# Accumulating expert chunks into the residual by DMA instead of a combine stage

## Chip, cores, metric

One core of one Trainium2 chip. The metric is the device time of one execution in microseconds (us), lower is better.

## What is computed

One decoder layer over 1024 tokens of width 1024, in float32: a mixing block (differential attention and a gated recurrence) with its residual, then a hierarchical mixture of experts with its residual, then a final norm. The part that the change touches, cut from the reference (each token goes to 2 of 32 experts):

```python
gates = pg_sel[:, None] * jax.nn.softmax(top_v, axis=-1)
...
def run_chunk(args):
    ct, cg, e = args
    xc = xpad[ct]
    hdn = jax.nn.silu(xc @ w_g[e]) * (xc @ w_u[e])
    return (hdn @ w_d[e]) * cg[:, None].astype(xc.dtype)
...
out = jnp.zeros((t + 1, d), xf.dtype).at[slot_tok].add(y.reshape(p, d))[:t]
...
x = x + hier_moe(hn, ...)
return rms_norm(x, final_norm_w)
```

## The kernel before

Six stages run one after the other, each a block with a barrier at its end: projection and recurrence, attention, mix_out, route, experts, combine.

mix_out writes the residual x2 to memory (x2_d, 1024 rows) and the normed rows twice (hn_d, two copies of 1024 rows, line 873), so that a row number can tell a token's first choice from its second.

route (from line 1085) picks each token's group and two experts on VectorE, counts the tokens of each expert with two products on TensorE, gives each of the 2048 pairs a slot, and finds with 16 products (line 1282) for each slot of each chunk of 128 the number of its entry: 47 columns, 32 chunks of one expert each and 15 for what overflows. An empty slot gets a number beyond the bounds. The gates are computed at its end (lines 1257 to 1263). SP loads the first experts' weights meanwhile.

experts (from line 1290) takes one chunk per expert, 32 of them, in a loop over pairs of steps. Every engine's order is written out by hand. Of each expert's weights, three loads of 2048 KB issued by SP (lines 1075 and 1081) into two buffers that stand in turn, ScalarE takes the rounded part (line 1338) and VectorE the rest (line 1342), in 12 units per expert; TensorE runs three products for each (lines 65, 67, 69): first gate and up (ps_gu), then down (ps_y). Pool gathers the chunk's rows (line 1363) into one of two buffers x_sb, and TensorE transposes them (line 1377). Two steps later VectorE copies the result to y_sb (line 1412), and Pool scatters the rows to y_d, which has a row for each of the 2048 pairs (line 1371). Pool's order in the loop is: gather of chunk n + 3, scatter of chunk n, and so on. Both indirect transfers leave out rows beyond the bounds. SP waits for each scatter's landing and then frees y_sb (await_y, lines 1415 and 1416), between the loads of gate and up and the load of down. A loop for more chunks (more_chunks) runs only if an expert has over 128 tokens; here each scatter stands 32 times in the trace, so it didn't run.

In step 31 SP also loads x2 whole into the second weight buffer (line 1461). combine (from line 1635) then loads y in 16 pieces and the final norm's weights; VectorE adds two products with the gates per tile of 128 tokens (lines 1693 and 1695), ScalarE squares, sums, takes the root and scales (lines 1708, 1709, 1717), Pool multiplies by the weights (line 1680), SP stores.

Of the kernel before, what the change touches and what calls it, by code (L numbers as in the profile page):

```python
# [5 lines left out]
P = 128  # L6
# [7 lines left out]
SEQ = 1024  # L14
# [779 lines left out]
def mix_out(nc, io, persist):  # L794
# [5 lines left out]
    with ExitStack() as ctx:  # L800
# [49 lines left out]
        def _(sp):  # L850
# [6 lines left out]
            def emit(a, b):  # L857
# [9 lines left out]
                if at := stage(a, b, 1):  # L867
                    n, half, par = at
                    sp.wait_ge(x2_ready, n + 1)
                    sp.dma_start(persist["x2_d"][span(n * P, P), :], x2_sb[:, par]).then_inc(x2_out[par], 16)  # L870
                    sp.wait_ge(hn_ready, n + 1)
                    for copy in range(2):
                        sp.dma_start(persist["hn_d"][copy][span(n * P, P), :], hn_sb[:, par]).then_inc(hn_out[par], 16)

            tile_steps(sp, emit)
            for par in range(2):
                sp.wait_ge(x2_out[par], 16 * (TT // 2))
                sp.wait_ge(hn_out[par], 32 * (TT // 2))
# [7 lines left out]
        def _(act):  # L886
# [4 lines left out]
            def emit(a, b):  # L891
# [13 lines left out]
                if at := stage(a, b, 0):  # L905
# [3 lines left out]
                    need(act, hn_out[par], half * 32)  # L909
# [175 lines left out]
def route(nc, io, persist):  # L1085
# [5 lines left out]
    logits, gates, extra = (persist[n] for n in ("logits", "gates", "extra"))  # L1091
    with ExitStack() as ctx:
# [37 lines left out]
        in_chunk = sb("in_chunk", [P, 2 * TT, CHUNKS])  # L1130
        found = sb("found", [P, 2, CHUNKS])
        ps = ctx.enter_context(nc.psum_tensor("ps_pos", [P, HALF], F32))
# [8 lines left out]
        found_sums = sem("found_sums")  # L1141
        dve_own = sem("dve_own4")
# [3 lines left out]
        def _(sp):  # L1146
# [4 lines left out]
            load_down(sp, io, persist, m, 1, 1)  # L1151

        @block.gpsimd
        def _(pool):
# [8 lines left out]
            pool.iota(entry[:, :], [[SEQ, 2], [P, TT]], base=1, channel_multiplier=1, **f).then_inc(set_up, 1)  # L1163
# [4 lines left out]
            pool.wait_ge(set_up, 10)  # L1168

            pool.affine_select(out=earlier[:, :], in_=ones[:, :], compare_op=ALU.is_gt, fill=0.0, base=0,  # L1170
                               pattern=[[1, P]], channel_multiplier=-1).then_inc(set_up, 1)

# [8 lines left out]
        def _(dve):  # L1181
# [34 lines left out]
            dve.sem_inc(counts_asked, 1)  # L1216
            dve.wait_ge(counted, 1)
# [3 lines left out]
            dve.wait_ge(set_up, 11)  # L1221
# [11 lines left out]
            for which in range(2):  # L1233
# [22 lines left out]
            dve.wait_ge(exp_given, 1)  # L1256
            link(dve.tensor_reduce(gsum[:, :], gexp[:, :, :], AX.X, ALU.add))
            link(dve.reciprocal(gsum[:, :], gsum[:, :]))
            dve.wait_ge(exp_given, 2)
            link(dve.tensor_scalar(diff[:, 2, :], diff[:, 1, :], 1.0, None, ALU.add))  # L1260
            link(dve.reciprocal(diff[:, 2, :], diff[:, 2, :]))
            link(dve.tensor_tensor(gates[:, 0, :], diff[:, 2, :], gsum[:, :], ALU.mult))
            link(dve.tensor_tensor(gates[:, 1, :], gates[:, 0, :], diff[:, 1, :], ALU.mult))

            dve.wait_ge(found_sums, 1)
            link(dve.tensor_scalar(found[:, 0, :], ps_e[:, 0:CHUNKS], 0.0, float(4 * SEQ), ALU.is_equal, ALU.mult))
            link(dve.tensor_tensor(found[:, 0, :], found[:, 0, :], ps_e[:, 0:CHUNKS], ALU.add))
            link(dve.tensor_scalar(found[:, 1, :], found[:, 0, :], -1.0, None, ALU.add))
            link(dve.tensor_copy(persist["entries"][:, :], found[:, 1, :]))

        @block.tensor
        def _(pe):
            pe.wait_ge(set_up, 11)
# [15 lines left out]
def experts(nc, io, persist):  # L1289
# [5 lines left out]
    entries, hn_d, y_d = (persist[n] for n in ("entries", "hn_d", "y_d"))  # L1295
    gu_raw, d_raw, m = (persist[n] for n in ("gu_raw", "d_raw", "main_sems"))
    hn_rows = hn_d.rearrange("c t d -> (c t) d")
    with ExitStack() as ctx:
# [19 lines left out]
        pool_seen = sem("pool_seen")  # L1318
        block = ctx.enter_context(nc.Block("experts"))
# [34 lines left out]

# [5 lines left out]
        def gather(pool, q, n, par, chunk):  # L1360
# [4 lines left out]
                                    bounds_check=2 * SEQ - 1, oob_is_err=False).then_inc(q.x_in[par], 16)  # L1365

        def scatter_y(pool, q, n, par, chunk):
# [416 lines left out]
```

## Time and profile before

| what | value |
|---|---|
| median of 3 runs | 1267.52 us (1262.85 to 1268.95) |
| span of the profiled execution | 1267.6 us |
| TensorE busy | 1076.4 us, 85% |
| VectorE busy | 864.6 us, 68% |
| ScalarE busy | 719.3 us, 57% |
| Pool busy | 176.1 us, 14% |
| DMA | 285.78 MB, mean 225 GB/s |
| DMA queue of SP (q1) | 268.30 MB, 60.1% of 16 engines |
| DMA queue of Pool (q0) | 17.06 MB, 3.6% of 16 engines |
| memory read, written | 255.97 MB, 33.55 MB |

The profiled execution's own time is its span. The shares are means over stages with different limits: the experts' stage runs from about 600 to 1216 us, the combine stage from there to the end. A share of the DMA engines of 1.00 means that all 16 were moving packets the whole time. A matmul counts as busy from its start to a modelled end, so a busy TensorE is read together with the pace of its chunks.

### The profile page before, as it was taken

How to read it: one execution, taken by the hardware profiler on the slowest of the kernel's cores; microseconds unless marked ns; L12 is line 12 of the kernel's file. 1: busy time of each engine (PE TensorE's matmuls, PEld its weight loads, DVE VectorE, ACT ScalarE, POOL GpSimd, SP SyncE). 2: the span in 40 equal slices, each digit the busy share in tenths (PEclk: the TensorE clock that was granted, in tenths of full speed). 3: DMA queues.
4: the chain of work that ended last, by engine and by line, in shares of the span. 5: the costliest groups of instructions: out<-in, count | busy, mean ns of one | idle time of the engine just before them, and what ended most of it. 6: DMA issues, size and time to landing. Idle time of an engine off the chain costs nothing. (4 is left out here: it accounts for less than half of the span.)

```text
span 1267.6 us, 15706 instructions
## 1 busy us (share of the span) xinstructions
PE 1076.4 (85%) x5045; PEld 875.5 (69%) x5045; DVE 864.6 (68%) x1100; ACT 719.3 (57%) x931; POOL 176.1 (14%) x176
## 2 busy tenths in 40 slices
PE   4999999965777799982699999999999999999900
PEld 3788767853666578872588888888888878787700
DVE  6200565314777763327599999999999989899836
ACT  6211555413766742220577777777777767777524
POOL 1000000010000000002112112211221124141316
PEclk7899999987988989985799999999999999999965
DMA  7111111022446364427489999999999999999574
GB/s 224 34 66 34 37 62 33 1 54 50 100 100 155 105 241 177 143 101 264 165 299 368 383 374 369 373 381 365 367 365 366 358 360 371 358 372 365 195 287 194
DMA packets 122658, 285.78 MB, mean 225 GB/s; under 512 B 11681, under 2 KB 22081, under 8 KB 122625
## 3 DMA queue, kind: packets, MB, share of 16 engines
q1 hardware_dynamic: 113280, 268.30, 60.1%
q0 software_dynamic: 9344, 17.06, 3.6%
q8 instruction: 18, 0.29, 0.1%
q14 instruction: 16, 0.12, 0.0%
HBM read 255.97 MB, written 33.55 MB: 228 GB/s over the span
## 5 line engine op out<-in xcount | busy, mean ns | idle before, releaser
L1338 ACT ACTIVATE w_hi<-qkvT 128x1024 fp32r<-128x1024 f32 x192 | 195.1, 1057 | 66.5 <-PE ps_gu L69 23.6
L1342 DVE TENSOR_TENSOR w_lo<-qkvT,w_hi 128x1024 fp32r<-128x1024 f32 x192 | 223.7, 1216 | 10.4 <-ACT w_hi L1338 10.2
L65 PE MATMUL ps_gu<-w_hi,x_hi 128*128 128x512 f32 x512 | 165.8, 405 | 9.0 <-DVE x_lo L1386 8.4
L67 PE MATMUL ps_gu<-w_lo,x_hi 128*128 128x512 f32 x512 | 162.2, 397 | 0.0
L69 PE MATMUL ps_gu<-w_hi,x_lo 128*128 128x512 f32 x512 | 162.2, 397 | 0.0
L1342 DVE TENSOR_TENSOR w_lo<-gate_up,w_hi 128x1024 fp32r<-128x1024 f32 x128 | 149.1, 1216 | 9.5 <-ACT w_hi L1338 9.5
L1338 ACT ACTIVATE w_hi<-gate_up 128x1024 fp32r<-128x1024 f32 x128 | 128.7, 1058 | 32.9 <-DMA gate_up<-in_w_exp_up 18.9
L65 PEld LDWEIGHTS ps_gu<-w_hi,x_hi 128*128 128x128 f32 x512 | 93.8, 190 | 33.0 <-DVE x_lo L1386 6.4
L69 PEld LDWEIGHTS ps_gu<-w_hi,x_lo 128*128 128x128 f32 x512 | 96.9, 189 | 24.0
L67 PEld LDWEIGHTS ps_gu<-w_lo,x_hi 128*128 128x128 f32 x512 | 96.7, 189 | 23.9
L65 PE MATMUL ps_proj<-hT_hi,w_hi 128*128 128x512 f32 x320 | 101.5, 399 | 0.0
L69 PE MATMUL ps_proj<-hT_hi,w_lo 128*128 128x512 f32 x320 | 99.4, 392 | 0.0
L67 PE MATMUL ps_proj<-hT_lo,w_hi 128*128 128x512 f32 x320 | 99.4, 392 | 0.0
L1356 POOL COPY y_entry<-entries 128x1 int32 (+1 forms) x32 | 39.6, 1238 | 407.1 <-DVE y_sb L1412 407.1
L310 DVE TENSOR_TENSOR w_lo<-w_raw,w_hi 128x1024 fp32r<-128x1024 f32 x20 | 24.5, 1224 | 102.1 <-ACT w_hi L212 102.1
L65 PE MATMUL ps_y<-w_hi,h_hi 128*128 128x512 f32 x256 | 83.7, 408 | 2.6 <-DVE h_lo L1408 2.6
L69 PE MATMUL ps_y<-w_hi,h_lo 128*128 128x512 f32 x256 | 80.8, 396 | 0.0
L67 PE MATMUL ps_y<-w_lo,h_hi 128*128 128x512 f32 x256 | 80.7, 396 | 0.0
L731 PE MATMUL ps_s<-kk,qq 128*128 (+4 forms) x192 | 48.3, 390 | 35.0 <-DMA qq<-q_parts 17.9
L1342 DVE TENSOR_TENSOR w_lo<-down,w_hi 128x1024 fp32r<-128x1024 f32 x64 | 75.2, 1214 | 0.0
L1338 ACT ACTIVATE w_hi<-down 128x1024 fp32r<-128x1024 f32 x64 | 65.8, 1055 | 9.0 <-PE ps_gu L69 9.0
L65 PEld LDWEIGHTS ps_proj<-hT_hi,w_hi 128*128 128x128 f32 x320 | 60.8, 190 | 14.4 <-issue 1.9
(239 smaller groups left out, 1782.9 us busy)
## 6 DMA issues: line engine op xcount, KB each, us to landing
qkvT<-in_w_exp_gate SPq DMA_DIRECT2D x16, 2048.0 KB
qkvT<-in_w_exp_up SPq DMA_DIRECT2D x16, 2048.0 KB
qkvT<-in_w_exp_down SPq DMA_DIRECT2D x16, 2048.0 KB
gate_up<-in_w_exp_gate SPq DMA_DIRECT2D x16, 2048.0 KB
gate_up<-in_w_exp_up SPq DMA_DIRECT2D x16, 2048.0 KB
down<-in_w_exp_down SPq DMA_DIRECT2D x16, 2048.0 KB
w_raw<-in_w_in SPq DMA_DIRECT2D x10, 1024.0 KB, 5.2
kk<-k_parts SPq DMA_DIRECT2D x16, 512.0 KB, 7.0
```

The source lines that it names most:

```text
L65: nc_mm(o, lh, rh[h], start=start, stop=False)
L67: nc_mm(o, lh, rl[h], start=False, stop=False)
L69: last = nc_mm(o, ll, rh[h], start=False, stop=stop)
L310: ins = dve.tensor_tensor(w_lo[:, c % 2], w_raw[:, c // 2, :, (c % 2) * P:(c % 2 + 1) * P], w_hi[:, c % 2].bitcast(F32), ALU.subtract)
L731: mm = pe.matmul(ps_s[c][:, cols], qq[:, c, qt], keys, start=part == 0, stop=part == 1)
L1338: act.activation(two(w_hi, r), raw_unit(u, par), ACT.Copy).then_inc(q.split_high, 1)
L1342: dve.tensor_tensor(two(w_lo, r), raw_unit(u, par), two(w_hi, r).bitcast(F32), ALU.subtract).then_inc(q.split_low, 1)
L1356: pool.tensor_copy(copy[:, par:par + 1], entries[:, span(chunk, 1)]).then_inc(ready, 1)
```

## The change

The outputs of the experts are multiplied by their gates as they leave PSUM, and added to x2 in memory by an accumulating indirect DMA. For that the route stage computes the gates before the slots and sends them through the same products as the entries (94 columns), which gives a gate for each slot (slot_gate). Both choices of a token now have the same row number, so hn_d is written once. Empty slots are given rows of their own, 128 spare rows behind x2_d's 1024, which are set to zero, with a gate of 0; they are inside the add's bounds and beyond the gather's. Pool waits for each add's landing right behind its issue and then frees y_sb, since two adds may meet in one row; SP waits for y no more. The combine stage is replaced by finish: a load of x2 in 8 tiles, square, sum and root on ScalarE, reciprocal and one product on VectorE, a store with a buffer of its own per tile.

```diff
@@ mix_out
-                    for copy in range(2):
-                        sp.dma_start(persist["hn_d"][copy][span(n * P, P), :], hn_sb[:, par]).then_inc(hn_out[par], 16)
+                    sp.dma_start(persist["hn_d"][span(n * P, P), :], hn_sb[:, par]).then_inc(hn_out[par], 16)
@@ route
+            sp.wait_ge(zeros_set, 1)
+            sp.dma_start(persist["x2_d"][SEQ:SEQ + P, :], zeros[:, :]).then_inc(spare_out, 16)
+            sp.wait_ge(spare_out, 16)
...
             dve.sem_inc(counts_asked, 1)
+            dve.wait_ge(exp_given, 1)
+            link(dve.tensor_reduce(gsum[:, :], gexp[:, :, :], AX.X, ALU.add))
...
+            link(dve.tensor_tensor(gates[:, 1, :], gates[:, 0, :], diff[:, 1, :], ALU.mult))
...
-            dve.tensor_tensor(in_chunk[:, :, :], in_chunk[:, :, :],
+            dve.tensor_tensor(chunk_has[:, :, 0, :], in_chunk[:, :, :],
                               entry[:, :].unsqueeze(2).to_broadcast([P, 2 * TT, CHUNKS]), ALU.mult)
+            dve.tensor_tensor(chunk_has[:, :, 1, :], in_chunk[:, :, :],
+                              gates[:, :, :].rearrange("p w t -> p (w t)").unsqueeze(2).to_broadcast([P, 2 * TT, CHUNKS]),
+                              ALU.mult)
...
-            link(dve.tensor_scalar(found[:, 0, :], ps_e[:, 0:CHUNKS], 0.0, float(4 * SEQ), ALU.is_equal, ALU.mult))
+            link(dve.tensor_scalar(found[:, 0, :], ps_e[:, 0:CHUNKS], 0.0, spare[:, 0:1], ALU.is_equal, ALU.mult))
...
+            link(dve.tensor_copy(persist["slot_gate"][:, :], ps_e[:, CHUNKS:2 * CHUNKS]))
...
-                mm = pe.matmul(ps_e[:, 0:CHUNKS], at_place[:, n, :], in_chunk[:, n, :], start=n == 0, stop=n == 2 * TT - 1)
+                mm = pe.matmul(ps_e[:, 0:2 * CHUNKS], at_place[:, n, :],
+                               chunk_has[:, n].rearrange("p a c -> p (a c)"), start=n == 0, stop=n == 2 * TT - 1)
@@ experts
-        def scatter_y(pool, q, n, par, chunk):
+        def add_y(pool, q, n, half, par, chunk):
 
             pool.wait_ge(q.y_ready, n + 1)
             take_entries(pool, y_entry, q.y_entry_ready, n, par, chunk)
-            pool.indirect_dma_start(out=y_d, in_=y_sb[:, par], in_offset=None,
+            pool.indirect_dma_start(out=x2_d, in_=y_sb[:, par], in_offset=None,
                                     out_offset=bass.IndirectOffsetOnAxis(ap=y_entry[:, par:par + 1], axis=0),
-                                    bounds_check=2 * SEQ - 1, oob_is_err=False).then_inc(q.y_out[par], 16)
+                                    bounds_check=SEQ + P - 1, oob_is_err=True, compute_op=ALU.add).then_inc(q.y_out[par], 16)
+
+            pool.wait_ge(q.y_out[par], half * 16 + 16)
+            pool.sem_inc(q.y_free, 1)
...
-        def take_y(dve, q, par):
-            dve.tensor_copy(two(y_sb, par), ps_y[:, :, :]).then_inc(q.y_ready, 1)
-
-        def await_y(sp, q, half, par):
-            sp.wait_ge(q.y_out[par], half * 16 + 16)
-            sp.sem_inc(q.y_free, 1)
+        def take_y(dve, q, par, chunk):
+            dve.tensor_scalar(two(y_sb, par), ps_y[:, :, :], slot_gate[:, span(chunk, 1)], None,
+                              ALU.mult).then_inc(q.y_ready, 1)
...
-                if has(s, 2):
-                    await_y(sp, m, half - 1, par)
...
-                    sp.dma_start(x2_all(persist), persist["x2_d"].rearrange("(t p) n -> p t n", p=P)
-                                 ).then_inc(persist["x2_in"], 16)
+                    sp.dma_start(persist["final_w"][:, :],
+                                 io["final_norm_w"].partition_broadcast(P)).then_inc(persist["final_w_in"], 16)
@@ combine becomes finish
             for t in range(TT):
+                sp.dma_start(x2_sb[:, t], x2_d[t * P:(t + 1) * P, :]).then_inc(x2_in[t], 16)
             for t in range(TT):
                 sp.wait_ge(o_ready, t + 1)
+                sp.dma_start(out[0][t * P:(t + 1) * P, :], o_sb[:, t]).then_inc(o_out, 16)
...
+            link(act.activation(stat[:, 1, 0:1], eps[:, :], ACT.Sqrt))
+            for t in range(TT):
+                act.wait_ge(x2_in[t], 16)
+                link(act.activation(junk[:, t % 2], x2_sb[:, t], ACT.Square, accum_out=stat[:, 0, t:t + 1]))
                 act.activation(stat[:, 1, t:t + 1], stat[:, 0, t:t + 1], ACT.Sqrt, bias=eps[:, 0:1],
                                scale=1.0 / D).then_inc(root_ready, 1)
...
             for t in range(TT):
+                dve.wait_ge(root_ready, t + 1)
+                link(dve.reciprocal(stat[:, 2, t:t + 1], stat[:, 1, t:t + 1]))
+                dve.scalar_tensor_tensor(out=o_sb[:, t], in0=x2_sb[:, t], scalar=stat[:, 2, t:t + 1], in1=norm_w[:, :],
+                                         op0=ALU.mult, op1=ALU.mult).then_inc(o_ready, 1)
```

## Rows read from the trace of the kernel before

**Rows 1.** Timeline of VectorE, y copies: start us, us, line, operation.
```profile
650.96 1.21 DVE L1412 COPY y_sb<-ps_y 128x1024 f32<-128x1024 f32 x1
...
976.99 1.22 DVE L1412 COPY y_sb<-ps_y 128x1024 f32<-128x1024 f32 x1
...
1165.95 1.21 DVE L1412 COPY y_sb<-ps_y 128x1024 f32<-128x1024 f32 x1
```

**Rows 2.** Stage table: busy us per engine, granted clock, DMA share, GB/s.
```profile
595.00:600.00 5.00, 3.60 (x17) 3.43 (x17) 1.46 (x8) 0.00 (x0) 0.00 (x0) 0.50 0.00 0
...
700.00:800.00 100.00, 100.00 (x465) 81.04 (x464) 95.29 (x90) 78.32 (x83) 19.00 (x22) 1.00 1.00 377
...
1220.00:1240.00 20.00, 0.00 (x0) 0.00 (x0) 15.29 (x12) 10.18 (x16) 6.62 (x2) 0.50 0.97 386
```

**Rows 3.** DMA view, 660 to 977 us: packets, MB, share; issues, landing us.
```profile
q1 hardware_dynamic: 45319, 108.95, 92.9%
q0 software_dynamic: 5040, 8.89, 7.4%
...
y_d<-y_sb,y_entry POOLq DMA_INDIRECT x17
x_sb<-hn_d,entry POOLq DMA_INDIRECT x17, 8.0
```

**Rows 4.** Waits, 660 to 1150 us: total us, times, longest us.
```profile
ACT w_hi L1338 <- DMA gate_up<-in_w_exp_up: 16.4, 5, 5.9
```

**Rows 5.** Timeline of Pool in the experts' stage, columns as before.
```profile
654.27 1.08 POOL L1371 DMA_INDIRECT y_d<-y_sb,y_entry  x1 [0.92 <-POOL y_entry L1356]
...
797.31 0.94 POOL L1356 COPY y_entry<-entries 128x1 int32 x1 [12.90 <-DVE y_sb L1412]
799.14 1.09 POOL L1371 DMA_INDIRECT y_d<-y_sb,y_entry  x1 [0.89 <-POOL y_entry L1356]
...
801.39 1.13 POOL L1363 DMA_INDIRECT x_sb<-hn_d,entry  x1 [0.88 <-POOL entry L1356]
...
1209.83 0.98 POOL L1371 DMA_INDIRECT y_d<-y_sb,y_entry  x1 [0.86 <-POOL y_entry L1356]
```

**Rows 6.** Line 1416 in three windows: when SP had passed y's wait.
```profile
L1416 SPq EVENT_SEMAPHORE  x1: 17/17/17, 658.3 to 658.3; - x1
...
L1416 SPq EVENT_SEMAPHORE  x1: 17/17/17, 806.6 to 806.6; - x1
...
L1416 SPq EVENT_SEMAPHORE  x1: 17/17/17, 1213.0 to 1213.0; - x1
```

**Rows 7.** Timeline of TensorE: the transposes of gathered rows.
```profile
823.67 1.03 PE L1377 MATMUL ps_t<-ident,x_sb 128*128 128x128 f32 x8
```

**Rows 8.** Timeline of the route stage, columns as before.
```profile
581.79 0.46 DVE L1218 COPY pos<-ps_pos 128x288 f32<-128x288 f32 x1 [2.39 <-PE ps_pos L1277]
...
589.40 0.94 DVE L1243 TENSOR_TENSOR in_chunk<-in_chunk,entry 128x752 f32<-128x752 f32 x1
...
591.53 7.06 PE L1282 MATMUL ps_entry<-in_chunk,at_place 128*128 128x47 f32 x32 [9.78 <-DVE at_place L1246]
```

**Rows 9.** Groups from 1216 us: busy us, mean ns, idle before.
```profile
L1680 POOL TENSOR_TENSOR o<-gate_up,final_w 128x1024 f32<-128x1024 f32 x8 | 23.6, 2964 | 24.4 <-ACT gate_up L1717 20.1 <-DMA out<-o 4.3
L1693 DVE SCALAR_TENSOR_TENSOR gate_up<-y,gates,gate_up 128x1024 f32<-128x1024 f32 x8 | 16.3, 2032 | 15.9 <-DMA y<-y_d 15.9
...
L1708 ACT ACTIVATE y<-gate_up 128x1024 f32<-128x1024 f32 x8 | 8.5, 1056 | 38.6 <-DVE gate_up L1695 38.5
L1709 ACT ACTIVATE stat<-stat,eps 128x1 f32<-128x1 f32 x8 | 2.4, 294 | 0.2
```

**Rows 10.** Tile y from 1216 us: landing of its loads.
```profile
DMA to landing us min/median/max: 3.6/10.2/15.3
```

**Rows 11.** Timeline of SP from 1214 us: first loads.
```profile
1216.36 0.83 SPq L1664 DMA_DIRECT2D y<-y_d  x2
```

More of the change, by code:

```diff
@@ L907, in emit @@
                     act.wait_ge(x2_ready, n + 1)
-                    need(act, hn_out[par], half * 32)
+                    need(act, hn_out[par], half * 16)
                     need(act, hn_turned, n - 1)
@@ L1085, in route @@
 def route(nc, io, persist):
-    logits, gates, extra = (persist[n] for n in ("logits", "gates", "extra"))
+    logits, extra = (persist[n] for n in ("logits", "extra"))
     with ExitStack() as ctx:
@@ L1130, in route @@
         in_chunk = sb("in_chunk", [P, 2 * TT, CHUNKS])
+        chunk_has = sb("chunk_has", [P, 2 * TT, 2, CHUNKS])
         found = sb("found", [P, 2, CHUNKS])
+        gates = sb("gates", [P, 2, TT])
+        spare = sb("spare", [P, 1])
+        zeros = sb("zeros", [P, D])
         ps = ctx.enter_context(nc.psum_tensor("ps_pos", [P, HALF], F32))
@@ L1141, in route @@
         found_sums = sem("found_sums")
+        zeros_set = sem("zeros_set")
+        spare_out = sem("spare_out")
         dve_own = sem("dve_own4")
@@ L1294, in experts @@
     ident, extra = persist["ident"], persist["extra"]
-    entries, hn_d, y_d = (persist[n] for n in ("entries", "hn_d", "y_d"))
+    entries, hn_rows, x2_d, slot_gate = (persist[n] for n in ("entries", "hn_d", "x2_d", "slot_gate"))
     gu_raw, d_raw, m = (persist[n] for n in ("gu_raw", "d_raw", "main_sems"))
-    hn_rows = hn_d.rearrange("c t d -> (c t) d")
     with ExitStack() as ctx:
@@ L1318, in experts @@
         pool_seen = sem("pool_seen")
+        sp_seen = sem("sp_seen")
         block = ctx.enter_context(nc.Block("experts"))
@@ L1632, in _, with finish @@
             more_chunks(pe, chunk)
-def combine(nc, io, persist, out):
-    gates, x2_in, x2_sb = persist["gates"], persist["x2_in"], x2_all(persist)
+def finish(nc, io, persist, out):
+    x2_d, x2_sb, norm_w = persist["x2_d"], x2_all(persist), persist["final_w"]
     with ExitStack() as ctx:
@@ L1656, in combine @@
         dve_own = sem("dve_own6")
-        block = ctx.enter_context(nc.Block("combine"))
+        block = ctx.enter_context(nc.Block("finish"))
         @block.sync
@@ L1661, in _ @@
             for t in range(TT):
-                for which in range(2):
-                    row = which * SEQ + t * P
-                    sp.dma_start(y_sb[:, which, t], persist["y_d"][row:row + P, :]).then_inc(y_in[t], 16)
-                if t == 0:
-                    sp.dma_start(norm_w[:, :], io["final_norm_w"].partition_broadcast(P)).then_inc(norm_w_in, 16)
+                sp.dma_start(x2_sb[:, t], x2_d[t * P:(t + 1) * P, :]).then_inc(x2_in[t], 16)
             for t in range(TT):
                 sp.wait_ge(o_ready, t + 1)
-                sp.dma_start(out[0][t * P:(t + 1) * P, :], o_sb[:, t % 2]).then_inc(o_out[t % 2], 16)
-            for par in range(2):
-                sp.wait_ge(o_out[par], 16 * (TT // 2))
+                sp.dma_start(out[0][t * P:(t + 1) * P, :], o_sb[:, t]).then_inc(o_out, 16)
+            sp.wait_ge(o_out, 16 * TT)
         @block.gpsimd
@@ L1757, in build @@
             persist["x5_sb"] = moe.enter_context(nc.sbuf_tensor("x5_sb", [P, 2, D], F32))
+            persist["final_w"] = moe.enter_context(nc.sbuf_tensor("final_w", [P, D], F32))
             route(nc, io, persist)
             experts(nc, io, persist)
-            combine(nc, io, persist, out)
+            finish(nc, io, persist, out)
 _INS = ["x", "mix_norm_w", "w_in", "lambda_q1", "lambda_k1", "lambda_q2", "lambda_k2", "head_norm_w", "conv_w",
```

97 lines of the change are left out of this document (32 added, 65 removed).

## Prediction

> **What bounds the kernel now.** I looked first at when the experts' stage runs, because the change touches every one of its 32 chunks. The y copies of the vector engine mark the chunks: one starts at 650.96, the nineteenth at 976.99, the twenty-ninth at 1165.95 us [rows 1]. The first eighteen periods are (976.99 - 650.96)/18 = 18.11 us each, and all 28 average (1165.95 - 650.96)/28 = 18.39 us. [...] The queue of weight loads, q1, moved 108.95 MB in 92.9% of 317 us, so 2.70 us of all 16 engines per MB. Pool's queue, q0, moved 8.89 MB in 7.4%, 2.64 us per MB. The two shares sum to 100.3%: the queues take turns on the same engines. One chunk's demand is three loads of 2048 KB, 6.29 MB or 17.0 us, and one gather and one scatter. These 34 moved 8.89 MB, 0.261 MB or 64 rows of 4096 B each [rows 3], so half of a chunk's 128 slots are empty and moved nothing; both together cost 0.523 MB or 1.38 us. The demand is 18.39 us per chunk, against TensorE's 18.11, and 18.39 is also the mean period measured. The early chunks ran at TensorE's pace on loads made ahead; later ScalarE waits for a gate_up load, up to 5.9 us at a time [rows 4]. **So the stage ends when the DMA engines are through, its lead is already spent, and each us added to a chunk's transfers is paid, about 28 times.** The tail, the combine stage, is a second and separate bound: it starts with the load at 1216.36 [rows 11] and lasts 51.2 us to the span's end.
>
> **The change in the experts' stage.** The scatter becomes an accumulating one into x2_d. Two things grow. First, empty slots now point to spare rows inside the bounds, so all 128 rows move and not 64. Second, the sum needs the old row: each row of 4096 B is read from SBUF, its target is read from memory, and the sum is written. No accumulating DMA stands in this trace, so I bound its price by the row price of q0: 2.64 us per MB is 0.0108 us per row for 16 engines. Low end: the old row's read lies beside the rest and costs nothing (one pass), 128 - 64 = 64 rows more, +0.69 us per chunk, 28 x 0.69 = +19.4 us. Middle: an engine's time goes by what it reads (two passes), 2 x 128 - 64 = 192 rows more, +2.08 us, 28 x 2.08 = +58.1 us. High end: two reads and a write all count (three passes), 320 rows more, +3.46 us, +96.9 us. Below nothing it can't go, as the rows written are a superset of the old ones. I take the middle. [...]
> [...]
>
> **Waits moved with it.** SP no longer waits for y's transfer between two loads (L1416); Pool does, straight after the issue, and what is queued behind it is Pool's next gather, for which TensorE's transposes wait. Now: Pool's copy starts at 797.31, the scatter's issue runs 799.14 to 800.23, the gather's issue starts at 801.39 and ends at 802.52 [rows 5]. That is 5.2 us of Pool per chunk. The scatter landed by 806.6, 6.4 us after its issue; one with few loads beside it, issued at 654.27 for 1.08 us, by 658.3, 3.0 us [rows 5, 6]. So four real rows per engine cost 3.4 us of turns against the loads, 0.85 us each. The add has eight per engine: 3.0 + 8 x 0.85, and eight more reads at 16 x 0.0108 = 0.17 us, gives 11.2 us. Pool then needs 5.2 + 11.2 = 16.4 us per chunk, less than the period of about 20.5. The gather starts 11.2 us later; its rows are wanted 22.3 us after its old start (801.39 to 823.67 [rows 7]), it lands in a median of 8.0 [rows 3], and 3 us are left even at the old period. I cost this wait at nothing; the cover is that margin, and without it each us late is a us of the chunk. SP's removed wait frees nothing, since the engines it feeds are full. The multiplication by the gate rides in the same y copy of 1.21 us on VectorE [rows 1], which is not the bound: nothing. The dropped second hn_d copy lies under the mixing stage's TensorE work: nothing.
>
> **Route.** The gates' six small operations move in front of VectorE's wait for the counts, which lasts 2.39 us [rows 8]: hidden. On its chain come one more 128x752 multiplication, 0.94 us [rows 8], and a small copy, 0.2. The 16 products that find the entries get 94 columns for 47; they take 7.06 us [rows 8] and can grow by nothing (if weight loads set their pace) up to as much again; I take 1. Sum +2.1 us, bounds +1.1 to +8. The store of zeros queues behind SP's loads, but the DMA engines are idle from 595 to 600 us, before the stage ends [rows 2]: nothing.
>
> **The end.** The last scatter ended its issue at 1210.81 and landed by 1213.0 [rows 5, 6]; with nothing beside it the add costs 192 rows more, +2.1 us. Then the stage's end, unchanged, and the tail. Before, 16 loads of y and two VectorE passes per tile, of 2.0 us each, and Pool's product of 2.96 us, for which 20.1 us of waiting on ScalarE and 4.3 on a store stand [rows 9]: a chain over four engines, 51.2 us. After: 8 loads, 8 stores. ScalarE needs 1.06 + 0.29 us per tile [rows 9] and the steps between, 1.6 at most; from a first landing after 3.6 us [rows 10] 8 x 1.6 = 12.8, then VectorE at most 2.0, so 18.4 us to the last store's issue. The transfers are the longer side: 8.39 MB at the 386 GB/s of 1220 to 1240 us [rows 2] is 21.7 us, with the start 22.5. Saved: 51.2 - 22.5 = 28.7 us (24 if loads and stores hinder each other, 31 if stores keep within 20).
>
> **Sum** against the profiled span, 1267.6 us, which is the median of the runs (1267.52): +58.1 + 2.1 + 2.1 - 28.7 = +33.6, so 1301 us.
>
> **Rivals.**
> One pass: an engine reads the old row beside its other work. [...] +19.4 + 0.7 + 2.1 - 28.7 = -6.5: 1261 us. It is the one on the other side. The point that decides: the add's price per chunk is below (28.7 - 4.2)/28 = 0.9 us.
> Hidden: adds run where the loads leave gaps, and the period stays 18.39. The shares' sum of 100.3% [rows 3] speaks against it. Only the tail is left: 1241 us.
> Dearer: three passes, +96.9 + 3.5 + 2.1 - 28.7, 1341 us. Or the wait in Pool's queue becomes the bound, from a landing of 15.3 us on (20.5 - 5.2): if both reads of a row take turns with the loads, 3.0 + 16 x 0.85 = 16.6 us, a period of 21.8, +95 us and so also about 1339. For it speaks that the loads always have packets waiting [rows 2]; against it that turns are seen only per row.
> [...]
>
> **How the numbers follow.** Two passes 55%: own range 1288 to 1314 (the bounds of route and tail, and the 28 chunks at +-10%). One pass 17%. Hidden 5%. Dearer 23%. The range leaves out the hidden case, the lower third of one pass and the upper half of the dearer: 1258 to 1342. A measurement of this kernel can't tell less than about 0.5% (6 us) from no change. Faster: hidden and over half of one pass, 15%. Within: the rest of one pass, 9%. Slower 76%.
>
> **What the new profile would show.** Right: q0's share of the experts' stage at about (0.69 + 2.77)/20.5 = 17%, periods of 20.5 us from the fifth chunk or so, longer waits of ScalarE for gate_up loads, TensorE below 90%, Pool's gathers still in time, a tail of some 22 us after the barrier. One pass: a share of 11%, periods of 19.1. Dearer through Pool: TensorE waiting for x_sb and gaps in the DMA share. Wrong in the other half: a tail whose loads and stores together need 30 us or more, or a route longer by 5 us.

## The result, and the profile after

The changed kernel takes 1289.70 us (median of 4 runs, 1281.89 to 1299.33) against 1265.18 us (4 runs, 1260.62 to 1268.95) of the kernel before: a ratio of 1.0188, 95% interval 1.0152 to 1.0225. It is slower by 1.9%. Forecast were 1301 us and a range of 1258 to 1342. The profiled execution took 1295.59 us with a span of 1293.8, which is 26.2 us more than the span before; the forecast sum was +33.6. Some executions of a kernel are over 1.5% longer than its fastest and are called slow: among the experiments this holds for two of the four of e2 and two of the four of e11, so their medians are not used below without a word on it.

The 26.2 us, place by place, from the y copies and the tail's first load. The first y copy starts 1.1 us later (652.09 for 650.96). From the first to the twenty-ninth, 28 periods: 1208.94 - 652.09 = 556.85 us for 514.99, +41.9, a mean of 19.89 for 18.39. The last three chunks: 1253.11 - 1208.94 = 44.17 us for 41.45 (the last copy of before starts at 1207.40), +2.7. From the last y copy to the tail's first load: 1268.95 - 1253.11 = 15.84 us for 8.96, +6.9. The tail: 24.85 us for 51.2, -26.4.

The y copies of the new kernel (timeline of VectorE; columns as in rows 1):

```profile
652.09 1.28 DVE L1429 TENSOR_SCALAR y_sb<-ps_y,slot_gate 128x1024 f32<-128x1024 f32 x1
669.75 1.28 DVE L1429 TENSOR_SCALAR y_sb<-ps_y,slot_gate 128x1024 f32<-128x1024 f32 x1
697.89 1.28 DVE L1429 TENSOR_SCALAR y_sb<-ps_y,slot_gate 128x1024 f32<-128x1024 f32 x1
716.90 1.28 DVE L1429 TENSOR_SCALAR y_sb<-ps_y,slot_gate 128x1024 f32<-128x1024 f32 x1
...
1208.94 1.28 DVE L1429 TENSOR_SCALAR y_sb<-ps_y,slot_gate 128x1024 f32<-128x1024 f32 x1
```

The periods are not an even 20.5. They are 17.7, 28.1, 19.0, 18.1 and so on: TensorE's own pace of 18.1, with seven longer ones among the 28, between 21.0 and 28.1 us. The DMA view of 660 to 977 us answers to rows 3:

```profile
q1 hardware_dynamic: 41403, 99.76, 83.3%
q0 software_dynamic: 4609, 12.48, 17.4%
...
x_d<-y_sb,y_entry POOLq DMA_INDIRECT x17, 9.2
x_sb<-hn_d,entry POOLq DMA_INDIRECT x16, 7.7
```

q0's share went from 7.4 to 17.4%. The weight loads' share fell, and with it what they moved (99.76 MB for 108.95). The waits from 652 to 1210 us (total, times, longest) tell who paid:

```profile
POOL entry L1370 <- DMA x_d<-y_sb,y_entry: 219.7, 28, 8.9
...
PE ps_t L1394 <- DMA x_sb<-hn_d,entry: 37.2, 5, 8.7
...
ACT w_hi L1353 <- DMA gate_up<-in_w_exp_up: 16.6, 4, 4.9
```

Pool stands 28 times behind an add, some 8 us each. ScalarE's wait for gate_up loads has hardly grown (16.4 us in rows 4). New is the middle line: TensorE waits five times for gathered rows, 37.2 us in all. The first of these stretches, on Pool, VectorE and TensorE in turn (timelines; in brackets the idle time before and what ended it):

```profile
653.62 4.33 POOL L1370 COPY y_entry<-entries 128x1 int32 x1 [23.64 <-DVE y_sb L1429]
658.93 5.63 POOL L1385 DMA_INDIRECT x_d<-y_sb,y_entry  x1 [0.99 <-POOL y_entry L1370]
672.77 2.84 POOL L1370 COPY entry<-entries 128x1 int32 x1 [8.21 <-DMA x_d<-y_sb,y_entry]
676.52 5.12 POOL L1377 DMA_INDIRECT x_sb<-hn_d,entry  x1 [0.91 <-POOL entry L1370]
```

```profile
674.35 1.22 DVE L1357 TENSOR_TENSOR w_lo<-qkvT,w_hi 128x1024 fp32r<-128x1024 f32 x1
...
676.09 4.62 DVE L1357 TENSOR_TENSOR w_lo<-qkvT,w_hi 128x1024 fp32r<-128x1024 f32 x4
```

```profile
687.70 1.54 PE L1394 MATMUL ps_t<-ident,x_sb 128*128 128x128 f32 x6 [8.07 <-DMA x_sb<-hn_d,entry]
```

The y copy ended at 653.37, but the add's issue ended only at 664.56, its rows landed 8.21 us later, and the gather's issue ended at 681.64. The transposes start at 687.70, 8.07 us late. Rows 5 have such a copy and two issues at 0.94, 1.09 and 1.13 us. The stage table (columns as in rows 2) shows what such a gap brings with it:

```profile
680.00:700.00 20.00, 12.30 (x46) 10.17 (x47) 9.27 (x9) 7.91 (x9) 5.56 (x6) 0.74 0.90 321
688.00:692.00 4.00, 4.00 (x14) 3.44 (x13) 1.24 (x2) 2.30 (x3) 0.00 (x0) 0.50 1.05 287
740.00:760.00 20.00, 20.00 (x93) 16.23 (x93) 19.11 (x19) 15.98 (x17) 4.60 (x5) 1.00 1.04 375
```

TensorE is busy 12.30 of 20 us, and the granted clock is 0.74 in the mean. From 688 to 692 us, right behind the gap, TensorE is busy all the time at 0.50, the lower of the two levels in these traces, and two products of 128x512 start 0.85 us behind the two before them; the undisturbed stretch has 1.00, and there it is 0.47 us. The gap costs itself and slower products behind it: its period is 28.1 us, 10.0 more than 18.1, for a gap of 8.07.

The route stage answers to rows 8 (VectorE's timeline, then TensorE's):

```profile
582.29 0.46 DVE L1237 COPY pos<-ps_pos 128x288 f32<-128x288 f32 x1 [1.04 <-PE ps_pos L1291]
...
589.90 0.94 DVE L1262 TENSOR_TENSOR chunk_has<-in_chunk,entry 128x752 f32<-128x752 f32 x1
590.76 0.93 DVE L1264 TENSOR_TENSOR chunk_has<-in_chunk,gates 128x752 f32<-128x752 f32 x1
...
601.12 0.21 DVE L1283 COPY slot_gate<-ps_entry 128x47 f32<-128x47 f32 x1
```

```profile
592.89 7.14 PE L1296 MATMUL ps_entry<-chunk_has,at_place 128*128 128x94 f32 x32 [10.70 <-DVE at_place L1268]
```

The wait for the counts is down from 2.39 to 1.04 us, as the gates' operations stand ahead of it. The added multiplication on VectorE takes 0.93 us. The 16 products on TensorE, now with 94 columns for 47, run as 32 passes and take 7.14 us together for 7.06.

The end answers to rows 9 to 11: the last y copy, the last add's issue, the semaphore that shows its landing, the tail's first loads, and the tail's groups (the semaphore's row gives durations in ns and the first and last start).

```profile
1253.11 1.28 DVE L1429 TENSOR_SCALAR y_sb<-ps_y,slot_gate 128x1024 f32<-128x1024 f32 x1 [4.10 <-PE ps_y L69]
```

```profile
1255.61 1.55 POOL L1385 DMA_INDIRECT x_d<-y_sb,y_entry  x1 [0.87 <-POOL y_entry L1370]
```

```profile
L1390 POOLq EVENT_SEMAPHORE  x1: 17/17/17, 1262.0 to 1262.0; - x1
```

```profile
1268.95 3.83 SPq L1668 DMA_DIRECT2D gate_up<-x_d  x8
```

```profile
L1696 DVE SCALAR_TENSOR_TENSOR o<-gate_up,stat,final_w 128x1024 f32<-128x1024 f32 x8 | 10.3, 1284 | 0.3
L1685 ACT ACTIVATE junk<-gate_up 128x1024 f32<-128x1024 f32 x8 | 8.4, 1050 | 3.4 <-DMA gate_up<-x_d 3.4
```

### The profile page after: what moved, and what is told of

It reads as the page before. It is cut to its first block and busy times, and to the rows that moved or that the text cites. A ratio compares the mean times of both kernels' runs of the same rounds, so it can differ in the third digit from the quotient of the medians.

```text
span 1293.8 us, 15677 instructions
## 1 busy us (share of the span) xinstructions
PE 1087.1 (84%) x5045; PEld 885.3 (68%) x5045; DVE 848.9 (66%) x1094; ACT 713.9 (55%) x924; POOL 220.7 (17%) x170
## 5 line engine op out<-in xcount | busy, mean ns | idle before, releaser
L1353 ACT ACTIVATE w_hi<-gate_up 128x1024 fp32r<-128x1024 f32 x128 | 130.5, 1059 | 38.3 <-DMA gate_up<-in_w_exp_up 16.6
L65 PE MATMUL ps_y<-w_hi,h_hi 128*128 128x512 f32 x256 | 87.0, 422 | 2.7 <-DVE h_lo L1425 2.7
L1403 DVE TENSOR_TENSOR x_lo<-ps_t,x_hi 128x1024 fp32r<-128x1024 f32 x32 | 39.1, 1223 | 70.0 <-ACT x_hi L1399 70.0
L67 PE MATMUL ps_y<-w_lo,h_hi 128*128 128x512 f32 x256 | 83.5, 408 | 0.0
L1394 PE MATMUL ps_t<-ident,x_sb 128*128 128x128 f32 x256 | 38.7, 301 | 45.6 <-DMA x_sb<-hn_d,entry 45.6
L1399 ACT ACTIVATE x_hi<-ps_t 128x1024 fp32r<-128x1024 f32 x32 | 32.7, 1023 | 78.6 <-PE ps_t L1394 78.6
L1357 DVE TENSOR_TENSOR w_lo<-down,w_hi 128x1024 fp32r<-128x1024 f32 x64 | 75.3, 1216 | 0.2 <-ACT w_hi L1353 0.2
```

The costliest lines, as they stand in the source:

```text
L65: nc_mm(o, lh, rh[h], start=start, stop=False)
L67: nc_mm(o, lh, rl[h], start=False, stop=False)
L1353: act.activation(two(w_hi, r), raw_unit(u, par), ACT.Copy).then_inc(q.split_high, 1)
L1357: dve.tensor_tensor(two(w_lo, r), raw_unit(u, par), two(w_hi, r).bitcast(F32), ALU.subtract).then_inc(q.split_low, 1)
L1394: mm = pe.transpose(ps_t[:, k // 4, (k % 4) * P:(k % 4 + 1) * P], x_sb[:, par, k * P:(k + 1) * P], ident[:, :])
L1399: act.activation(x_hi[:, par], turned_rows(ps_t[:, :, :]), ACT.Copy).then_inc(q.x_high, 1)
```

## The experiments

Each kernel was compared with the kernel before on the same chip; the ratios are those. A difference between kernels of different batches is a difference of ratios, times 1266 us. Batch one: e1 to e4 (before: 1266.72). Batch two: e5 to e8 (before: 1268.30). Batch three: e9 to e11 (before: 1263.29). Periods are means of the 28 from the first y copy, unless it is said otherwise. Brackets behind a time give the lowest and highest run, brackets behind a ratio its 95% interval.

**e1_gather_first: the changed kernel, with the wait behind the gather.** Pool issues the next gather straight behind the add, and only then waits for the add.

```diff
+            step(3, 1)
             with pool.Fori(0, NE // 2 - 2) as i:
                 for par in range(2):
-                    step(i * 2 + (3 + par), 1 - par)
                     add_y(pool, m, i * 2 + par, i, par, i * 2 + par)
-            step(NE - 1, 1)
+                    step(i * 2 + (4 + par), par)
+                    added(pool, m, i, par)
```

> The kernel after, with one edit: Pool issues the next chunk's gather right behind the add and only then waits for the add's landing. The same rows move. In the kernel after, TensorE stood 45.6 us in six waits for gathered rows, and the 28 periods of the experts' stage average 19.9 us. Theory D (the DMA engines' work sets the stage: 84.0% and 17.0% of them are taken from 652 to 1180 us): the late gathers only stood where the loads would have been late, the waits of 45.6 us turn into waits for weights, the mean period stays at 19.7 to 20.0 us, and the time stays within 5 us of the kernel after (1285 to 1295 us). Theory P (the wait in Pool's queue sets it): the waits go, the period falls to the 18.4 us of the kernel before, and the time is 40 us under the kernel after, about 1250 us.

1281.94 us (1280.70 to 1284.01), ratio 1.0118 (1.0082 to 1.0154): 8.9 us less than the changed kernel, and as each ratio is known to 0.4%, some 2 to 15 us. It is 3 us under what the expectation's theory D allowed, and 32 us above theory P's. Its DMA view (652 to 1180 us) and its waits (652 to 1210 us):

```profile
q1 hardware_dynamic: 69748, 168.39, 86.0%
q0 software_dynamic: 7776, 21.22, 17.0%
...
x_d<-y_sb,y_entry POOLq DMA_INDIRECT x27, 12.2
```

```profile
ACT w_hi L1353 <- DMA qkvT<-in_w_exp_up: 62.0, 11, 6.9
ACT w_hi L1353 <- DMA gate_up<-in_w_exp_up: 59.0, 12, 6.0
```

The waits for x_sb are gone. ScalarE's waits for weights, foretold for the changed kernel, stand here, and the periods are steady: from the seventh on they lie between 19.5 and 21.0 us, and the mean of the 28 is 19.55. So two things were mixed in the changed kernel: more work for the DMA engines, which alone gives 19.55, and late gathers, which take the mean to 19.89 (28 x 0.34 = 9.5 us).

**e2_pads_out: the changed kernel, with the empty slots left out of the add.**

```diff
-                                    bounds_check=SEQ + P - 1, oob_is_err=True, compute_op=ALU.add).then_inc(q.y_out[par], 16)
+                                    bounds_check=SEQ - 1, oob_is_err=False, compute_op=ALU.add).then_inc(q.y_out[par], 16)
```

> The kernel after, with one edit: the add's bounds end at row 1023, so the rows of empty slots are left out and 64 rows per chunk are added instead of 128. Theory D: an added row takes two passes of an engine, so 64 rows fewer are 128 passes x 0.0108 us = 1.38 us per chunk, 28 x 1.38 = 39 us: 1251 us, periods of 18.5 us, Pool's queue share near 11%. If an added row takes one pass: 19 us, 1271 us. Theory P: the landing is shorter by 3 to 4 us, most late gathers go, about 1255 us too; this run does not tell D from P, but gives the price of the empty slots.

1317.84 us (1306.34 to 1328.08), ratio 1.0431 (1.0346 to 1.0517). By its lower two runs alone, 1306.34 and 1308.61, it is 1307.5 us or 3.2% over the kernel before. A miss by much: half the rows are gone, and the time is still longer than the changed kernel's, by 1.3% in the lower two runs and 2.4% in the ratios. Its waits, and Pool's timeline around one of its six late gathers (a seventh falls in the last chunks, 50.1 us in all):

```profile
PE ps_t L1394 <- DMA x_sb<-hn_d,entry: 40.8, 6, 8.6
```

```profile
853.48 4.34 POOL L1370 COPY y_entry<-entries 128x1 int32 x1 [6.32 <-DVE y_sb L1429]
858.74 5.64 POOL L1385 DMA_INDIRECT x_d<-y_sb,y_entry  x1 [0.92 <-POOL y_entry L1370]
872.59 3.35 POOL L1370 COPY entry<-entries 128x1 int32 x1 [8.21 <-DMA x_d<-y_sb,y_entry]
```

For weight loads ScalarE waits but once in the stage, 0.8 us: with TensorE standing 40.8 us in all, the loads are nearly always in time. Every fourth to sixth period is 27 to 29 us, because Pool's copies and issues are long at times and the landing stands between them and the gather. Here the late gathers set the pace.

**e3_both: e1 and e2 together.** The diff is the sum of the two.

> Both edits, gather before the wait and empty slots left out. Theory D: as the run with the slots left out, within 4 us (1247 to 1253 us), since that one is at TensorE's and the loads' pace already. Theory P: each edit alone does all, so the same. If the two causes add up instead, 10 us or more under the better single edit.

1287.41 us (1284.17 to 1291.82), ratio 1.0174 (1.0129 to 1.0219), a mean period of 19.64. The expectation, 1247 to 1253 us, is missed by 34 us. Against e2, of the same batch, the gather's place wins 20 us by e2's lower two runs and 30 by the medians. Against e1 nothing is won by leaving out half the added rows (19.64 for 19.55), though q0's share fell from 17.0 to 10.4%:

```profile
q0 software_dynamic: 7767, 14.05, 10.4%
```

The adds land after a median of 12.0 us, for 12.2 in e1 (652 to 1180 us). This broke the theory on which the forecast's sum rests, that a chunk costs its rows' mean over 16 engines. Half of all added rows, 6.6% of the engines' time, made no difference to the period.

**e4_before_pool_waits: the kernel before, with Pool waiting for its scatter.** SP's waits go, and Pool has one behind each scatter.

```diff
                                     bounds_check=2 * SEQ - 1, oob_is_err=False).then_inc(q.y_out[par], 16)
+            pool.wait_ge(q.y_out[par], half * 16 + 16)
+            pool.sem_inc(q.y_free, 1)
...
-                if has(s, 2):
-                    await_y(sp, m, half - 1, par)
```

> The kernel before (plain scatter, combine stage), with one edit: Pool, not SP, waits for each scatter's landing, straight behind its issue. No byte more moves. Theory D: no change, within 4 us of the kernel before. Theory P: the wait alone delays gathers by 6.4 us; where Pool's own instructions are slow too (4.3 us for a copy of 0.9) gathers come late: 10 to 25 us over the kernel before.

1269.20 us (1265.96 to 1280.40, 10 runs), ratio 1.0049 (1.0015 to 1.0083). The profiled execution has a wait for x_sb of 0.2 us and a mean period of 18.22. With a plain scatter, which lands in a median of 7.5 us, the same wait costs 2 us by the medians and 6 us by the ratio. That lies between the expectation's two theories. Alone the wait is cheap.

**e5_plain_gather_first: e1 without the sum.** The rows are written and not added, so what the kernel leaves out is the sum over a token's experts and the residual; everything else is as in e1.

```diff
-                                    bounds_check=SEQ + P - 1, oob_is_err=True, compute_op=ALU.add).then_inc(q.y_out[par], 16)
+                                    bounds_check=SEQ + P - 1, oob_is_err=True).then_inc(q.y_out[par], 16)
```

> Gather before the wait, and the accumulating operation is left out of Pool's transfer: all 128 rows of a chunk are written to x2_d instead of added, so the output is not the layer's (the sum over a token's experts and the residual is missing). Same rows, one pass of an engine instead of two, 0.0108 us per row on average or 8 x 0.173 = 1.38 us per chunk. Theory D (transfers bound the stage): 28 x 1.38 = 39 us under the run with only the gather moved (1282), stopped by TensorE's 18.1 us per chunk: period 18.1 to 18.4, about 1245 us. If the price of the sum were in the landing or in Pool, not in the engines' passes: 1275 us or more.

1244.26 us (1243.16 to 1246.54), ratio 0.9816 (0.9791 to 0.9841), as expected; mean period 18.30. So the summing alone is worth (1.0118 - 0.9816) x 1266 = 38 us, or 28 x (19.55 - 18.30) = 35 us in the periods. A second pass of 128 rows was forecast at 128 x 0.0108 = 1.38 us, 38.7 us in 28 chunks. And the 64 rows of empty slots, copied as this kernel does, show no cost: 18.30 is no more than the 18.39 of the kernel before, which leaves them out. (There SP also waits for y between two loads, so e3 against e1 is the cleaner pair.)
The trace keeps the start and duration of every packet, and they price the sum directly. From 652 to 1180 us nearly all of e5's rows of 4096 B in Pool's queue take 160 ns (mean). In e1 they fall into two groups: 1723 rows with a mean of 159 ns, and 3456, which is 27 adds of 128 rows, with a mean of 328 ns.

**e6_spread_all: e3, with the filled slots spread over the partitions.** The s-th slot of a chunk goes to partition 4 (s mod 32) + s div 32, and no longer to partition s. Nothing is moved more or less.

```diff
-            pool.iota(iota_p[:, :, :], [[0, 2 * TT], [1, P]], base=0, channel_multiplier=0, **f).then_inc(set_up, 1)
+            pool.iota(iota_p[:, :, :].rearrange("p n (a b) -> p n a b", b=4), [[0, 2 * TT], [1, 32], [32, 4]], base=0, channel_multiplier=0, **f).then_inc(set_up, 1)
```

> Gather before the wait, empty slots left out, and slot s of a chunk stands on partition 4 (s mod 32) + s div 32 instead of partition s, so that the 64 or so filled slots no longer stand on partitions 0 to 63. Leaving out the empty slots alone took 6.6% from Pool's queue share and nothing from the period (19.64 against 19.55 us). [...] Theory M (the mean over 16 engines sets it, with a slower rate per byte when half of the rows go): no change against the run with both edits, 1280 to 1290 us.

1242.87 us (1239.54 to 1244.38), ratio 0.9790 (0.9763 to 0.9818), 49 us under e3 by the ratios, where theory M had no change. All of the 28 periods are 18.1 us. Its DMA view (652 to 1180 us):

```profile
q1 hardware_dynamic: 74081, 180.30, 90.6%
q0 software_dynamic: 8208, 14.96, 11.7%
```

No engine waits for a weight load. The same rows, placed on other partitions, took the stage from 19.64 us to TensorE's pace. In e3 some 64 filled slots lie on partitions 0 to 63 and the upper half is empty. The adds land after a median of 8.1 us, for 12.0 in e3.
That in e3 some engines had more rows to move than others is the author's reading of this; the profile doesn't name a packet's engine, so it was not shown.
The packets' times differ with the placing too. Of the time in which any row of Pool's queue is under way (652 to 1180 us), more than eight are under way at once in 6% in e3 and in 25% in e6. With the empty slots kept it is 52% in e1 and 80% in e7, and with the plain scatter 1.4% in the kernel before and 8% in e8.

**e7_spread_rows_kept: e6, with the rows of the empty slots added again** (the diff of e2, taken back).

> Gather before the wait, filled slots spread over the partitions, empty slots still added. [...] Theory M: no change, 1282 us.

1262.53 us (1260.05 to 1263.98, 7 runs), ratio 0.9953 (0.9938 to 0.9967). The periods are 18.1 us at first and 18.7 to 19.3 from the seventh on, with a mean of 18.81 over the 28. Theory M's 1282 us is missed by 19. Now the empty rows cost 19.7 us (e6 is of the same batch), which they did not in e3 against e1.

**e8_before_spread: the kernel before, with the spreading alone** (the diff of e6).

> The kernel before with only the slots spread. [...] Theory M: no change.

1262.26 us (1261.17 to 1262.87), ratio 0.9950 (0.9932 to 0.9968), every period 18.1 but the first of 17.6, and no wait for a load. It is 6 us under the kernel before, where theory M had no change. Its shares are nearly those of the kernel before in the same window (92.1 and 7.5%):

```profile
q1 hardware_dynamic: 73932, 179.75, 92.1%
q0 software_dynamic: 8244, 15.10, 7.7%
```

The sum is 99.8%, and yet nothing waits for a load. So this sum does not tell that the DMA engines are the bound.

**e9_spread_out_wait: e6, with the wait ahead of the gather again** (the diff of e1, taken back). It asks whether the late gathers come from the place of the wait alone.

> Filled slots spread, empty slots left out, but Pool waits for the add's landing before it issues the gather, as in the kernel after. [...] Theory Q (late gathers come from the wait plus Pool's own slow instructions, 4.3 to 5.6 us where they usually take 0.9 to 1.6): they go on, a little shorter because the add lands with four filled rows per engine instead of eight: three to six stalls of 5 to 8 us, 1260 to 1285 us. Theory D alone (stalls only stood where loads would be late): 1243 to 1247 us.

1244.02 us (1242.61 to 1247.37), ratio 0.9840 (0.9784 to 0.9897), all periods 18.1 but one of 18.8. It misses what the theory of the wait had foretold; over e6 it is 1 us by the medians and 6 by the ratios, whose intervals overlap, so no cost is shown. Its Pool timeline:

```profile
847.38 1.22 POOL L1370 COPY entry<-entries 128x1 int32 x1 [8.62 <-DMA x_d<-y_sb,y_entry]
849.48 1.15 POOL L1377 DMA_INDIRECT x_sb<-hn_d,entry  x1 [0.88 <-POOL entry L1370]
```

The wait is there, 8.62 us, but the gather's issue takes 1.15 us (1.9 at most in the whole stage). Seven pairs of a long copy (4.3 to 4.4 us) and a long issue (5.6) stand in this stage too, but all ahead of the wait, at the add. So the late gathers need long Pool instructions behind the wait as well, at the gather, and here none fell there. The adds land after a median of 8.0 us, for 9.2 in the changed kernel (652 to 1180 us); the expectation's four and eight rows per engine are 64 and 128 rows divided by 16, an estimate.

**e10_last_wait_sp: e6, with SP in place of Pool waiting for the last add.**

```diff
             steps(sp, emit)
+            sp.wait_ge(m.y_out[1], 16 * (NE // 2))
+            sp.sem_inc(m.y_free, 1)
...
-                added(pool, m, n // 2, n % 2)
+                if n < NE - 1:
+                    added(pool, m, n // 2, n % 2)
```

> The fastest version so far (gather first, empty slots out, slots spread; 1242.9 us), with one edit: the landing of the 32nd add is waited for by SP, not by Pool. In the kernel after 6.5 us pass from that landing to the next stage's start, in the kernel before, where SP waits, 3.3 us. If Pool's own steps behind the wait (reading the count, the branch) are the difference, the time falls by about 3 us, to 1240 us, with 3.3 us between the landing and the next stage; if not, no change.

1238.30 us (1236.93 to 1240.43), ratio 0.9787 (0.9731 to 0.9843), 2.1% under the kernel before, the lowest median of all. Against e6 it is 4.6 us by the medians, but the ratios, 0.9787 and 0.9790, differ by 0.4 us, so the gain is shown by the traces and not by the times. First its semaphore and the tail's first loads, then those loads in e6:

```profile
L1478 SPq EVENT_SEMAPHORE  x1: 17/17/17, 1209.9 to 1209.9; - x1
```

```profile
1212.80 3.45 SPq L1676 DMA_DIRECT2D gate_up<-x_d  x7
```

```profile
1217.98 2.25 SPq L1672 DMA_DIRECT2D gate_up<-x_d  x5
```

From the landing to the next stage's first load it is 2.9 us here and 7.0 in e6, where the landing is seen at 1211.0 by Pool. The expectation said 3.3.

**e11_spread_kept_wait: the changed kernel with the spreading alone.** The rows of empty slots are added, and the wait stands ahead of the gather.

> The kernel after with one edit: the filled slots spread. The empty slots are still added, and Pool waits before the gather. With the gather first this was 1262.5 us (periods of 19.0). Theory D alone: 1262 to 1266 us. Theory Q: late gathers as in the kernel after, partly hidden behind the 0.9 us per chunk that the transfers need over TensorE's pace: 1270 to 1285 us.

Ratio 1.0161 (1.0054 to 1.0268), from 1294.13 and 1276.81 us; the other two runs took 1297.25 and 1332.37, and the median of the four is 1295.69. The last of them is the profiled one, so its rows show the mechanism and not its size:

```profile
PE ps_t L1394 <- DMA x_sb<-hn_d,entry: 60.8, 8, 7.9
```

```profile
878.57 3.33 POOL L1370 COPY entry<-entries 128x1 int32 x1 [8.21 <-DMA x_d<-y_sb,y_entry]
882.78 5.16 POOL L1377 DMA_INDIRECT x_sb<-hn_d,entry  x1 [0.88 <-POOL entry L1370]
```

By the ratios it is (1.0161 - 0.9953) x 1266 = 26 us above e7, which differs in the wait's place alone; the runs scatter widely, and the interval leaves 13 to 40 us. The ratio stands for 1286 us, at the upper end of the 1270 to 1285 expected. The DMA engines' work by itself would have given e7's time.

## Why the prediction was right or wrong

The direction, the range and the case (two passes) held, and the median is 11 us under the forecast. But the sum came out near for reasons that were partly others, and that is luck: of +33.6 forecast and +26.2 measured, the 28 periods were put 16.2 us too high, and the last three chunks (+2.7, in no term), the stage's end and the tail together 9.8 us too low.

**Two passes: right.** q0's share is 17.0% from 652 to 1180 us, 17.4% in the window of rows 3; 17% was forecast. The price of the sum alone is 35 to 38 us by e1 and e5, for 38.7 forecast, and an added row's packet takes 328 ns where a copied one takes 160. One pass and three passes are out. That it would be two, the term of 58.1 in the sum, was the author's choice, which no row of the kernel before shows; e1 and e5 showed it in its place, 328 ns for 160.

**The 64 rows of empty slots, 19.4 us of the 58.1: wrong.** They cost nothing (e3 against e1; e5 against before agrees). The failed step is the first one, "each us added to a chunk's transfers is paid", with a chunk's demand as the mean over 16 engines. The runs show that 64 rows on partitions 0 to 63 take as long as all 128 (19.64 us in e3, 19.55 in e1) and less when they are spread (18.1 in e6). That a fullest engine sets the period is the author's reading and was not shown.

An estimate can be made from it. Over 16 engines, 128 rows are 8 row passes of each in the mean and 64 rows are 4, and a pass is 16 x 0.0108 = 0.173 us by the row price of the prediction. It counts 8 passes for 128 rows, 8 too for 64 rows on partitions 0 to 63, as e3 took e1's time, 4 for 64 rows that are spread, and twice as many for an add, after e1 and e5. The weight loads' part is fitted to the kernel before, 18.39 - 16 x 0.173 = 15.6 us. For seven kernels (means of the 28 periods):

| kernel | row passes counted, gather + scatter or add | 15.6 + 0.173 a pass | measured |
|---|---|---|---|
| before | 8 + 8 | fitted | 18.39 |
| e5, all rows, no sum | 8 + 8 | 18.4 | 18.30 |
| e1, sum | 8 + 16 | 19.8 | 19.55 |
| e3, sum, empty slots out | 8 + 16 | 19.8 | 19.64 |
| e7, sum, spread | 4 + 16 | 19.1 | 18.81 |
| e6, sum, spread, empty slots out | 4 + 8 | 17.7, so TensorE's 18.1 | 18.1 |
| e8, before, spread | 4 + 4 | 17.0, so TensorE's 18.1 | 18.1 |

The estimate comes within 0.3 us everywhere, and no closer. Each mean of 28 holds some early periods at TensorE's 18.1, run on loads made ahead. The last ten periods of each trace are 18.90 us before, 18.54 in e5, 19.85 in e1, 19.91 in e3 and 19.12 in e7. Taking 0.173 a pass off these leaves 15.7 to 15.8 for the weight loads in the four kernels without SP's wait for y, and 16.1 in the kernel before. So the demand of 18.39 us, which the prediction found again in the measured mean of 18.39, agreed by chance: that mean is of eighteen periods of 18.11 and ten of (1165.95 - 976.99)/10 = 18.90.

The kernel before waited for loads as the forecast said, but not for the bytes alone: e8 takes all its waits for loads away, and 6 us, without one byte less. The reading of rows 3 failed in the same place. A sum of shares of 100.3% was read as full demand; e8 has 99.8% with no wait for a load, and e6 102.3%. A share adds up the times of the packets that were under way; it passes 1.00 (1.05 from 688 to 692 us in the changed kernel) and is here near 100% with waits for loads and without.

**Pool's wait, costed at nothing: wrong.** The landing was forecast at 11.2 us behind the issue's end and is 8.21 us in the stretch shown, so that term was even too high. What failed is "Pool needs 5.2 us per chunk", taken from the one chunk of rows 5. Pool's four instructions took 4.33 + 5.63 + 2.84 + 5.12 = 17.9 us around the first late gather, where the three that rows 5 show have 3.2 together. With 8.2 of landing the margin of 3 us is gone. The trace of the kernel before could have warned: three of its chunks have such a long copy and issue, of which this is one.

```profile
1110.82 4.34 POOL L1356 COPY y_entry<-entries 128x1 int32 x1 [11.88 <-DVE y_sb L1412]
1116.05 3.97 POOL L1371 DMA_INDIRECT y_d<-y_sb,y_entry  x1 [0.89 <-POOL y_entry L1356]
```

 The text named the right cover and the right sign for its failing (TensorE waiting for x_sb), but gave it to the dearer rival only. Its price is 8.9 us here (e1), 20 to 30 us in e2 and 26 us in e11, each of them roughly. In the sum, 28 x (19.55 - 18.39) = 32.5 for the DMA engines' work and 9.5 for late gathers make the 41.9 measured, for 58.1 forecast: 19.4 too much for rows that were free, 6.2 too much for the second pass (38.7), and 9.5 too little for a wait that was not free.

**Even periods of 20.5 and longer waits for gate_up loads: wrong in the changed kernel, shown in e1.** ScalarE's waits for loads are 16.6 and 8.9 us (gate_up and qkvT) in the changed kernel, where TensorE waits 37.2 for rows, and 59.0 and 62.0 in e1, where it waits for none; the two costs take turns rather than add, and e1 wins only 8.9 us.

**Route, +2.1: a size off by half.** The first gather's issue starts 1.5 us later (603.29 for 601.76), and the first y copy comes 1.1 us later. The gates' operations hid in the wait, as said; the added product took 0.93 us; the products' 94 columns, put at 1 us, took 0.08.

**The last add, +2.1: wrong, 6.9.** The add lands 1262.0 - 1257.16 = 4.8 us after its issue's end, for 2.2 us before: +2.6, near the forecast. The larger rest was in no term: from the landing to the next stage's first load it takes 1268.95 - 1262.0 = 7.0 us, for 1216.36 - 1213.0 = 3.4, +3.6. The prediction wrote "then the stage's end, unchanged", but the engine that waits had changed from SP to Pool. e10 gives the wait to SP, and the 7.0 us of e6 become 2.9 in the trace. The last 0.6 is the add's longer issue, 1.55 us for 0.98.

**The tail, 22.5: 24.85 measured.** 26.4 of the 28.7 us were saved. The transfers are the longer side, as said: in the DMA view of 1268 to 1294 us their 8.39 MB took 84.2% of 26 us, 21.9 us for 21.7 forecast, and ScalarE (1.05 + 0.29 us a tile) and VectorE (1.28) need less. Start and end together were put at 0.8 us and are 3.0.

```profile
q1 hardware_dynamic: 2304, 8.39, 84.2%
```

**The gate in the y copy: nothing, right.** The y copy went from 1.21 to 1.28 us on an engine that is not the bound. **hn_d's second copy and the removed wait of SP: nothing, not shown.** No run tries either alone. e4 has SP's wait removed too, and its trace has a mean period of 18.22 us for 18.39 and last ten of 18.41 for 18.90, so that wait may have held loads up a little; its time is not shorter.

**What stays open.** Which partition feeds which engine isn't in the profile; its packets show only that more than eight rows were seldom under way with the filled slots on partitions 0 to 63 (6% of the time in e3, 25% in e6). Another spreading was not tried. And Pool's long instructions: their size is shown, and their ends fit the last section, but what decides whether a copy takes 0.9 or 4.3 us was not tried, nor was a kernel that copies the entries ahead of the wait.

## What to carry to other kernels

Here an indirect DMA with half its slots filled, all on partitions 0 to 63, took as long as one with all 128 (periods of 19.64 and 19.55 us), and with the filled slots spread the period fell to 18.1. So spread the filled slots over the partitions before you count bytes, and judge a DMA bound by who waits for loads and not by a share near 100%. An accumulating DMA cost each row about twice here (328 ns for 160); leave empty slots out of it, which pays once the rows are spread (19.7 us of e7 over e6, and nothing of e1 over e3). Don't let the engine that issues gathers wait for a store ahead of the next gather (8.9 us here by e1, though none shown by e9), and give the last wait of a stage to the engine that opens the next one (4 us in the traces). With all of these, this change is worth 2.1% where it cost 1.9%.

## What the runs showed of the hardware

Pool's copies of entries have two groups of lengths: of 64 in the changed kernel ten take 2.77 to 4.34 us and the others 1.24 at most; in the kernel before three take 4.34 to 4.42 and the others 1.01 at most. In the kernel before, Pool's copy of 797.31 takes 0.94 us and ends at 798.25 [rows 5]. In the changed kernel the copy at 653.62 takes 4.33 us. The long ones end where a run of VectorE's w_lo operations ends: the copy at 672.77 ends at 675.61, the w_lo at 674.35 ends at 675.57; the gather's issue at 676.52 ends at 681.64, 0.93 us after the run of four w_lo that ends at 680.71. All ten copies of over 2.5 us in the changed kernel's stage end 0.03 to 0.05 us after a w_lo operation does. In e2, copy and run end at 857.82 and 857.78:

```profile
853.15 3.49 DVE L1357 TENSOR_TENSOR w_lo<-qkvT,w_hi 128x1024 fp32r<-128x1024 f32 x3
856.55 1.23 DVE L1357 TENSOR_TENSOR w_lo<-down,w_hi 128x1024 fp32r<-128x1024 f32 x1
```

So the long copies go with VectorE's w_lo. Why they end together was not shown.

Products with 94 columns in place of 47 took the same time (7.14 and 7.06 us for 32 passes), so from 47 to 94 columns the time did not follow the columns. A gap of 8 us in TensorE's work went with a fall of the granted clock, to 0.50 just behind it and 0.74 over the 20 us shown, so a late gather costs more than its gap. And without Pool's product beside it, VectorE's operation of the tail takes 1.28 us, where the like ones took 2.0 in the mean before [rows 9]. That mean is of two lengths: in the timeline of the kernel before, ten of the sixteen take 1.27 or 1.28 us, and the six that start while a product of Pool is under way take 3.24 to 3.30.
